# Log decays of a chunked scan: selecting weights, mask by token pairs, and a bias in the exponential

**Profile.** How to read it: one execution, slowest core, us unless ns; L and a number is a source line. 1 busy time by engine, 2 the same in 40 slices (tenths; PEclk the granted TensorE clock), 3 DMA queues, 4 the chain that set the end, 5 groups by cost and what they waited for, 6 DMA issues and landing times.

```text
span 2022.8 us, 39967 instructions
## 1 busy us (share of the span) xinstructions
PE 1964.1 (97%) x13770; PEld 1918.3 (95%) x13770; DVE 936.5 (46%) x1854; ACT 957.0 (47%) x1580; POOL 1241.2 (61%) x555
## 2 busy tenths in 40 slices
PE   7999999999999999999999999899999999999998
PEld 6999988999899999999989999899999999999998
DVE  4222057888636425221052220678885463354422
ACT  4433357777533444433343333577774334444432
POOL 6667754555566665667766677545555666656675
PEclk9999999999999999999999999999999999999999
DMA  4444433445444442444434444335455444434453
GB/s 173 145 145 154 156 103 117 165 172 172 151 147 151 139 145 95 144 145 148 157 111 145 138 158 156 95 119 173 164 171 168 138 146 145 146 104 146 152 170 109
DMA packets 88219, 292.26 MB, mean 144 GB/s; under 512 B 16848, under 2 KB 17872, under 8 KB 88144
## 3 DMA queue, kind: packets, MB, share of 16 engines
q1 hardware_dynamic: 68544, 249.13, 37.5%
q10 hardware_dynamic: 19600, 42.15, 5.9%
HBM read 269.29 MB, written 21.95 MB: 144 GB/s over the span
## 4 chain that ended last, share of the span: by engine, by line
PE 87%; DVE 6%; ACT 3%; DVEq 1%; POOL 1%; issue 1%; DMA 1%; ACTq 0%; SPq 0%; POOLq 0%
PE gb L1154 25%; PE gb L1158 25%; PE gb L1157 25%; PE kb L1349 2%; DVE gb L875 1%; POOL wlo L388 1%; PE kb L1313 1%; PE kb L1305 1%; PE kb L1338 1%; ACT ahi L498 1%; DVE alo L802 1%; PE kb L1331 1%; PE kb L1283 1%; PE gb L1235 1%; PE kb L1197 1%
## 5 line engine op out<-in xcount | busy, mean ns | idle before, releaser
L388 POOL TENSOR_TENSOR wlo<-wraw,whi 128x1024 fp32r<-128x1024 f32 x474 | 1139.9, 2405 | 699.0 <-ACT whi L465 649.9
L1154 PE MATMUL gb<-ahi,whi 128*128 128x336 f32 (+1 forms) x2256 | 717.2, 318 | 12.4 <-ACT bc L558 5.2
L1158 PE MATMUL gb<-ahi,wlo 128*128 128x336 f32 (+1 forms) x2256 | 713.3, 316 | 0.0
L1157 PE MATMUL gb<-alo,whi 128*128 128x336 f32 (+1 forms) x2256 | 712.5, 316 | 0.0
L465 ACT ACTIVATE whi<-wraw 128x1024 fp32r<-128x1024 f32 x469 | 490.0, 1053 | 191.4 <-PE gb L1154 145.5
L1154 PEld LDWEIGHTS gb<-ahi,whi 128*128 128x128 f32 x2256 | 425.6, 189 | 17.6 <-ACT bc L558 6.8
L1157 PEld LDWEIGHTS gb<-alo,whi 128*128 128x128 f32 x2256 | 425.8, 189 | 0.0
L1158 PEld LDWEIGHTS gb<-ahi,wlo 128*128 128x128 f32 x2256 | 424.6, 188 | 0.0
L1154 PE MATMUL gb<-bhi,whi 128*128 128x336 f32 (+1 forms) x1240 | 391.0, 315 | 1.1 <-DVE blo L1108 0.7
L1157 PE MATMUL gb<-blo,whi 128*128 128x336 f32 (+1 forms) x1240 | 388.9, 314 | 0.0
L1158 PE MATMUL gb<-bhi,wlo 128*128 128x336 f32 (+1 forms) x1240 | 388.9, 314 | 0.0
(11 more groups left out here) (197 smaller groups left out, 2032.9 us busy)
## 6 DMA issues: line engine op xcount, KB each, us to landing
wraw<-wts SPq DMA_DIRECT2D x474, 512.0 KB, 3.3
ssm_o<-tail ACTq DMA_DIRECT2D x32, 576.0 KB, 4.0
st<-ssm_in ACTq DMA_DIRECT2D x32, 512.0 KB, 3.3
x<-x_in ACTq DMA_DIRECT2D x2, 672.0 KB, 5.2
pool_o<-tail ACTq DMA_DIRECT2D x2, 540.0 KB, 4.7
y<-fo ACTq DMA_DIRECT2D x4, 256.0 KB, 2.2
tail<-pst_in ACTq DMA_DIRECT2D x2, 480.0 KB, 5.4
conv_o<-cso ACTq DMA_DIRECT2D x48, 13.5 KB, 2.5
```

Of the source, the lines that this page charges most:

```text
L388: pool.tensor_tensor(wlo[:, s, :], wraw[:, s, :], whi[:, s, :].bitcast(F32), ALU.subtract).then_inc(w_lo, 1)
L1154: ins = pe.matmul(gb[bank][:, 0:n], whi[:, slot, w], xh, start=first and j == 0, stop=False)
L1157: pe.matmul(gb[bank][:, 0:n], whi[:, slot, w], xl, start=False, stop=False)
L1158: ins = pe.matmul(gb[bank][:, 0:n], wlo[:, slot, w], xh, start=False, stop=last and j == tiles - 1)
```

**Old kernel.**

| what | value |
|---|---|
| time, median of 3 runs | 2021.56 us (2021.41 to 2024.52) |
| span of the profiled execution | 2022.8 us |
| TensorE busy | 1964.1 us (97%) |
| ScalarE busy | 957.0 us (47%) |
| VectorE busy | 936.5 us (46%) |
| GpSimd busy | 1241.2 us (61%) |
| TensorE's share of the chain that ended last | 87% |

**Computes.**

```python
acum = jnp.cumsum(dtc * a_neg.reshape(g, r), axis=2)
causal = jnp.tril(jnp.ones((chunk, chunk), dtype=bool))[:, :, None, None]
seg = acum[:, :, :, None] - acum[:, :, None, :]
lmat = jnp.exp(jnp.where(causal, seg, -jnp.inf))
cb = jnp.einsum('bcign,bcjgn->bcijg', cc, bc)
y_intra = jnp.einsum('bcijgr,bcjgrp->bcigrp', cb[..., None] * lmat, xdt)
...
y_inter = jnp.einsum('bcign,bcgrpn->bcigrp', cc, prev) * jnp.exp(acum)[..., None]
```

**Change tried.** The log decays of a head pair are now four products with one moving operand, `ss`. Its lower 64 rows hold the cumulated sums (high part and remainder, a row per head each), its upper 64 rows a 0/1 matrix over pairs of tokens. The stationary operand `selw` has ones in the rows of the wanted head, so it picks the head; ScalarE writes its lower rows for each tile, and its upper rows are fixed. The cumulated sum of the other token is no longer subtracted by TensorE but is the bias of the exponential, a column of `ncum` per chunk and head. What the pair rows leave above the diagonal is limited by a minimum with 1e30 and multiplied by a C-times-B matrix that GpSimd has set to zero there, once per group of heads.

```diff
-            def head_rows(L, t):
-
-                for h in range(2):
-                    ins = act.activation(rx[:, h, :], ss[:, :].bitcast(F32), ACT.Copy, scale=con[:, bass.ds(C_SEL + 2 * t + h, 1)])
-                ins.then_inc(rx_done, 1)
+            def head_weights(L, t):
+
+                rows = slice(0, 2 * N_HEADS)
+                act.activation(selw[rows, :].rearrange("p (h d) -> p h d", h=2), rep(con[rows, bass.ds(C_SEL + 2 * t, 2)], SELW // 2, 2),
+                               ACT.Copy).then_inc(sel_done, 1)
 
             def exp_l(L, t, q):
                 act.wait_ge(l_full, L * KI + t + 1)
-                act.activation(gb[2][:, :], gb[2][:, :], ACT.Exp)
-                n0 = CHUNKS[0][1]
-                act.activation(eab[:, q, :], gb[3][:, 2 * n0:2 * n0 + T], ACT.Exp).then_inc(e_exp, 1)
-                act.activation(gb[3][0:n0, 0:2 * n0], gb[3][0:n0, 0:2 * n0], ACT.Exp).then_inc(l_exp, 1)
+                for h, e0, e1 in ((0, 0, EAB0), (1, EAB0, T)):
+                    act.activation(eab[:, q, e0:e1], gb[2 + h][:, T:T + e1 - e0], ACT.Exp).then_inc(e_exp, 1)
+                    for c, (c0, n) in enumerate(CHUNKS):
+                        part = gb[2 + h][:, c0:c0 + n]
+                        ins = act.activation(part, part, ACT.Exp, bias=ncum[:, bass.ds(c * N_HEADS + 2 * t + h, 1)])
+                    ins.then_inc(l_exp, 1)
...
             def times_l(L, t, g):
 
-                dve.wait_ge(l_exp, L * KI + t + 1)
-                n0 = CHUNKS[0][1]
-                l4, e4 = (v[:, :].rearrange("p (c h i) -> p c h i", c=2, h=2) for v in (lx, gb[2]))
-                dve.tensor_tensor(l4, e4, rep(cb[:, g, n0:T].rearrange("p (c i) -> p c i", c=2), 2, 2), ALU.mult)
-                dve.tensor_tensor(lx0[0:n0, :, :], gb[3][0:n0, 0:2 * n0].rearrange("p (h i) -> p h i", h=2),
-                                  rep(cb[0:n0, g, 0:n0], 2, 1), ALU.mult).then_inc(m_done, 1)
+                dve.wait_ge(cb_causal, L * N_GROUPS + g + 1)
+                for h in range(2):
+                    dve.wait_ge(l_exp, 2 * (L * KI + t) + h + 1)
+                    ins = dve.scalar_tensor_tensor(lx[:, h, :], gb[2 + h][:, 0:T], FINITE, cb[:, g, :], ALU.min, ALU.mult)
+                ins.then_inc(m_done, 1)
...
             def log_l(L, t):
 
-                n0 = CHUNKS[0][1]
-                pe.wait_ge(rx_done, L * KI + t + 1)
-                for c in (1, 2):
-                    c0, n = CHUNKS[c]
-                    dst = gb[2][:, (c - 1) * 2 * P:c * 2 * P]
-                    pe.matmul(dst, lst[:, c0:c0 + n], rx[:, :, c0:c0 + n], start=True, stop=False)
-                    pe.matmul(dst, identr[:, :], rep(maskr[:, 0:P], 2, 1), start=False, stop=True)
-                dst = gb[3][0:n0, 0:2 * n0]
-                pe.matmul(dst, lst[:, 0:n0], rx[:, :, 0:n0], start=True, stop=False)
-                pe.matmul(dst, identr[0:n0, 0:n0], rep(maskr[0:n0, P:P + n0], 2, 1), start=False, stop=True)
+                pe.wait_ge(sel_done, L * KI + t + 1)
                 for h in range(2):
-                    ins = pe.matmul(gb[3][:, 2 * n0:2 * n0 + T], halfr[:, h * P:(h + 1) * P], rx[:, h, :], start=h == 0, stop=h == 1)
-                ins.then_inc(l_full, 1)
+                    pe.matmul(gb[2 + h][:, 0:T], selw[:, h * (P + EA):h * (P + EA) + P], ss[:, :], start=True, stop=True)
+                pe.matmul(gb[2][:, T:T + EAB0], selw[:, P:P + EA], ss[:, 0:EAB0], start=True, stop=True)
+                pe.matmul(gb[3][:, T:2 * T - EAB0], selw[:, P:P + EA], ss[:, EAB0:T], start=True, stop=True).then_inc(l_full, 1)
```

GpSimd's new part stands before its loop over the scan's steps, four calls per layer:

```diff
+            def causal(L, g):
+
+                n0 = CHUNKS[0][1]
+                pool.wait_ge(cb_free, L * N_GROUPS + g + 1)
+                pool.tensor_tensor(cb[:, g, 0:n0], cb[:, g, 0:n0], cc(C_TRI0, n0), ALU.mult)
+                late = cb[:, g, n0:T].rearrange("p (c i) -> p c i", c=2)
+                pool.tensor_tensor(late, late, rep(cc(C_TRI1), 2, 1), ALU.mult).then_inc(cb_causal, 1)
```

More of the change, by code:

```diff
@@ L102 @@
 MASKED = -30000.0
+FINITE = 1e30
+EA = 2 * HEAD_DIM
+SELW = 2 * (P + HEAD_DIM)
+EAB0 = 512 - T
 PW_UNITS = (2, 1, 1)
@@ L193, in build @@
         identr = sb("identr", [P, P], F32R)
-        halfr = sb("halfr", [P, 2 * P], F32R)
+        selw = sb("selw", [P, SELW], F32R)
+        ncum = sb("ncum", [P, DK])
         eps = sb("eps", [P, 2])
@@ L209, in build @@
         ss = sb("ss", [P, T], F32R)
-        lst = sb("lst", [P, T], F32R)
         dec = sb("dec", [P, 2 * DK + SEQS * N_HEADS])
-        rx = sb("rx", [P, 2, T], F32R)
         ztile = sb("ztile", [P, P])
@@ L245, in build @@
         sp = c.take(6, DK)
-        a4 = c.take(3, 4, N_HEADS)
+        a4 = c.take(3, 2, N_HEADS)
         c = Carve(flat(sq)[:, T:])
-        lx = c.take(4 * P)
-        lx0 = c.take(2, CHUNKS[0][1])
+        lx = c.take(2, T)
         xs = t_b[:, 2:4, :]
@@ L270, in build @@
         pooled = bc
-        own_in = flat(t_a)[:, 0:4 * P]
+        mask_in = flat(t_a)[:, 0:T]
         gb = [ctx.enter_context(nc.psum_tensor(f"gb{i}", [P, 512], F32)) for i in range(RING)]
@@ L278, in build @@
         s_con = sem("constants_landed")
+        s_mask = sem("pair_mask_landed")
         s_eps = sem("eps_ready")
@@ L315, in build @@
         cb_free = sem("cb_evicted")
-        rx_done = sem("head_rows_ready")
+        cb_causal = sem("cb_causal")
+        sel_done = sem("head_weights_ready")
         l_full = sem("log_l_ready")
@@ L434, in _ @@
                 if L == 0:
[L435 to L438, removed]
+                    pool.wait_ge(s_con, 16)
+                    pool.tensor_copy(maskr[:, :], cc(C_TRI1, 2 * P))
+                    pool.tensor_copy(identr[:, :], cc(C_ID)).then_inc(consts, 1)
                 run(L, 2, U0["dt"])
@@ L441, in _ @@
                 run(L, U0["dt"] + 2, U0["ssd"] + 1)
+                for g in range(N_GROUPS):
+                    causal(L, g)
                 with pool.Fori(0, N_GROUPS - 1) as g:
@@ L616, in ssd_step @@
                 if rows:
-                    head_rows(L, t + 2)
+                    head_weights(L, t + 2)
                 if g_next is not None:
@@ L639, in _ @@
             act.dma_start(con[:, :], con_in).then_inc(s_con, 16)
-            act.dma_start(own_in, own_dram).then_inc(s_con, 16)
+            even = own_dram.rearrange("(q e) n -> q e n", e=2)[:, 0, :]
+            for c, (c0, n) in enumerate(CHUNKS):
+                seen = P if c == 0 else 0
+                act.dma_start(mask_in[2 * N_HEADS:P, c0:c0 + n], even[:, seen:seen + n]).then_inc(s_mask, 16)
             act.wait_ge(s_eps, 1)
@@ L671, in _ @@
                         act.wait_ge(ss_done, L + 1)
-                        head_rows(L, 0)
+                        head_weights(L, 0)
                     silu_xbc(L, c, bc[:, c, :], c // 2, c % 2, (1 + c) % RING)
@@ L683, in _ @@
                 exp_l(L, 0, 0)
-                head_rows(L, 1)
+                head_weights(L, 1)
                 group_c_apart(L, 0)
@@ L767, in _ @@
             dve.memset(xp[:, :], 0.0)
-            dve.memset(halfr[HEAD_DIM:P, :].bitcast(F32), 0.0)
-            dve.memset(ss[:, :].bitcast(F32), 1.0)
-            dve.memset(lst[:, :].bitcast(F32), 1.0).then_inc(consts, 1)
+            dve.memset(selw[2 * N_HEADS:P, P:P + EA].bitcast(F32), 0.0)
             for half in range(2):
@@ L936, in ssd_step @@
                 dve.tensor_tensor(zb, zb, rpre[:, :], ALU.mult).then_inc(g_out, 1)
-                dve.wait_ge(e_exp, kt + 1)
+                dve.wait_ge(e_exp, 2 * kt + 2)
                 dve.wait_ge(y_full, kt + 1)
@@ L968, in _ @@
                         split_tile(L, k, G_F1A, 0)
+                    upper = slice(2 * N_HEADS, P)
+                    dve.wait_ge(s_con, 16)
+                    pairs = rep(con[upper, C_ID + 2 * N_HEADS:C_ID + P], 2, 2)
+                    dve.tensor_copy(selw[upper, 0:P].rearrange("p (q e) -> p q e", e=2), pairs)
+                    dve.tensor_copy(selw[upper, P + EA:SELW].rearrange("p (q e) -> p q e", e=2), pairs)
+                    dve.wait_ge(s_mask, 48)
+                    dve.tensor_copy(ss[upper, :], mask_in[upper, :]).then_inc(consts, 1)
+                    dve.drain()
                 inverse(L, ST_F1A, rpre)
@@ L1012, in dt_3 @@
                     for c in range(3):
-                        ins = dve.scalar_tensor_tensor(a4[:, c, :, :], rep(dt[:, c, :], 4, 1), -1.0, rep(ea[:, :], 4, 1), ALU.mult, ALU.mult)
+                        ins = dve.scalar_tensor_tensor(a4[:, c, :, :], rep(dt[:, c, :], 2, 1), -1.0, rep(ea[:, :], 2, 1), ALU.mult, ALU.mult)
                     ins.then_inc(a4_done, 1)
@@ L1020, in rows @@
                     dve.tensor_copy(ss[0:64, :], cum[0:64, 0:T])
-                    dve.tensor_copy(lst[96:128, :], cum[96:128, 0:T])
-                    dve.tensor_scalar(lst[64:96, :], cum[64:96, 0:T], -1.0, None, ALU.mult)
+                    dve.tensor_scalar(ncum[:, :], cum[:, T:T + DK], -1.0, None, ALU.mult)
                     dve.drain()
```

(16 more changed lines are left out.)

**Effect.** The edit hardly moved the run time (+0.31%).

The changed kernel takes 2028.85 us (median of 7 runs, 2026.88 to 2029.58) against 2021.56 us for the kernel before (median of 7, 2020.99 to 2024.52). The ratio is 1.0031, 95% interval 1.0021 to 1.0042: slower, where 2010.5 us had been forecast.

A forecast was written before the change was run, and what follows sets the result against it. TensorE was taken to set the scan's pace: 0.5 us saved less 0.15 us waiting, 0.35 us a step, times 30 is 10.5 us; perhaps 0.5 us a layer more, start-up copies taking back about 0.5. Forecast 2010.5 us, range 2004 to 2020.

The forecast's parts named there:

- ScalarE would take back 0.15 us: In each scan step, TensorE's product at 420.53 waits about 0.15 us on ScalarE's later eviction of the state products.
- TensorE's saving: In the scan's log-decay block, eight products become four: 1.16 to 0.66 us, 0.5 us less on the path per step.
- The path: In the scan, TensorE sets the pace and waits about 0.15 us on ScalarE's eviction; VectorE has slack, GpSimd is off path.
- the size of the exponentials: On ScalarE in each scan step, exponentials go from three to eight over the same columns, adding some 0.45 us to 1.05.
- opposite case: Six register-addressed biases cost 0.15 us more each; ScalarE sets the step, 0.4 us longer, 2033 us; slower: chance 0.09.
- A second term: At the product behind the eviction, the prediction counted only a wait of about 0.15 us from 420.53.
- 0.35 us gained: Net gain forecast for each scan step, times 30 is 10.5 us.
- the stage ahead of the scan: Before the loop, fewer VectorE and ScalarE operations were to give perhaps 0.5 us a layer.
- 0.21 us of slack: ScalarE's eviction of the state products had 0.21 us of slack against TensorE before the change.

**Why the prediction was wrong.**

The prediction was that 0.5 us a step would go from TensorE's path, that ScalarE would take back 0.15 us of it, and that the kernel would come to 2010.5 us. It measured 2028.85 us against 2021.56, ratio 1.0031. **The main cause is ScalarE: the change cuts its exponentials from three into eight and gives six of them a bias read from memory, and they span 1.82 us instead of 1.05. ScalarE then sets the scan's step, which grew from 12.93 to 13.14 us.** With the bias left out and the pieces joined to two plus two, everything else as in the change, the exponentials spanned 1.13 us, the step was 12.51 us and the kernel ran in 2013.56 us, ratio 0.9962, faster than before the change. With the eight kept and the bias alone left out it ran in 2016.01 us, ratio 0.9976. With the old products and the eight exponentials alone the step was 13.41 us and the kernel slower, 2032.27 us, ratio 1.0050.

- **TensorE's saving was right.** The prediction had the block of log decays fall from 1.16 to 0.66 us in the chain of waits. With ScalarE out of the way it took 0.69 us there, and by the starts in the timeline it fell from 1.07 to 0.60 us: 0.47 us less by either view, where 0.5 had been forecast. The whole step then shows 0.42 us less.
- **The path was right.** The prediction named the eviction of the state products, behind the exponentials on ScalarE, as what TensorE would wait for; the profile after shows that wait in nearly every step, 0.39 us long. VectorE and GpSimd were off the path as foreseen: with VectorE's minimum and GpSimd's masks unchanged the step fell to 12.51 us.
- **The term that failed was the size of the exponentials: 0.45 us more had been estimated, 0.77 us more was measured.** The estimate counted only the fixed cost of short instructions, from rows of instructions without a bias. With eight exponentials and no bias the span was 1.32 us, 0.27 over the old 1.05; the bias adds the other 0.50. Its price is 91 ns an instruction in the medians, 352 against 261 ns. The Trainium skill, "ScalarE: Activation LUTs", section "What ACT_TABLE_LOAD costs", says that each operand read through a per-partition pointer adds about 93 ns to an activation; the trace agrees. The prediction's opposite case had the right shape, at a chance of 0.09 for a slower kernel: exponentials with a bias longer than their width says, ScalarE setting the step, 0.4 us more a step where 0.21 was measured. It tied the price to biases addressed through a register; with the bias at a fixed column the time was 2029.59 us and the span still 1.82 us, so the register is not the reason.
- **A second term was left out: a product that waits costs more than one that follows.** The two passes of the product behind the eviction took 0.19 us of the chain when they followed other products without a gap, and 0.43 us after a wait. By the timeline they ran 0.35 us in the stream too, from 420.37, the first part under the products ahead of them; the prediction took 420.53, where the chain has them, as the time at which they needed the eviction. The two misses, 0.32 and 0.24 us, account for about the 0.56 us between 0.35 us gained and 0.21 us lost in a step.
- **The scan's steps explain 4.0 us of the loss; the rest was not forecast and is not settled.** The prediction gave the stage ahead of the scan 0.5 us of gain per layer for fewer operations on VectorE and ScalarE. There the group of small products that makes the cumulated sums held TensorE for 5.26 us instead of 3.92, and in every profile with the change's sums TensorE then ran at 1.2 GHz for 3.4 us or more in both layers. From the sums to the scan, the ten layers of these profiles took 1.0 us more in the mean than the old ones (27.4 against 26.4 us). With the scan's steps that would make about 6 us, inside the interval of 4.2 to 8.5 us. But the mean comes from the four layers with the longest falls of the clock (28.0 to 30.0 us). In the changed kernel's own profile, its fastest run, the two layers together are only 0.4 us longer. With the sums' products 128 rows wide again the kernel took 2026.90 us, ratio 1.0024; that does not separate from 1.0031. With idle products in the gaps ahead of the sums the clock still fell and the kernel took 2030.03 us, ratio 1.0036.

**What to carry to other kernels.**

Before work moves from a busy engine to an idle one, follow the idle engine's path to the next hand-over and add up what each instruction there will take with the operands it will have; a busy share of 47% says nothing about it. ScalarE had 0.21 us of slack at that hand-over, and 0.77 us was put in front of it. On ScalarE, count instructions and biases read from memory and not only columns: the six biases lengthened the step by 0.50 us (12.64 to 13.14), more than the 0.42 us that all the new products had taken off it.

**What the runs showed of the hardware that was not expected.**

- A bias read from memory lengthens an exponential of 80 to 128 columns by 91 ns, and it makes no difference whether its column is fixed or addressed through a register (1.82 us for the eight in both).
- A product of 64 columns in two passes that had to wait took 0.43 us of the chain, the same one behind others 0.19 us (0.35 us by the timeline, overlapped with the products ahead).
- The clock of TensorE fell to 1.2 GHz in a stretch where it was busy all the time: 6.00 of 6.00 us busy at a mean clock of 0.72. Before the fall it ran the group of small products for the sums. Over all profiles the clock fell behind that group in 13 of 14 layers with the change's three added products and in 1 of 6 without them. With the three products added to the kernel before, it fell for 3.4 us in both layers and the time did not move (ratio 0.9995). What a longer fall costs was not isolated.
